# Order of attention tiles, place of the value projection, and one halo GLU unit in a hybrid decoder block

### What does this kernel compute?

```python
h = rmsnorm(x, norm_mix_g)
z, xbc, dt_raw, glu = split(h @ w_in)
y = gated_grouped_rmsnorm(ssd(silu(causal_depthwise_conv(xbc, 4)), dt_raw), z)      # 1024 wide
a, g = split(glu)                                   # 1024 + 1024 columns
u = causal_depthwise_conv(a * sigmoid(g), K=31)     # needs the 30 tokens before
u = silu(layernorm(u))
x = x + concat([y, u]) @ w_out                      # 2048 -> 1024
q = rmsnorm(x, norm_xattn_g) @ w_q
k, v = split(rmsnorm(mem, norm_mem_g) @ w_kv)       # 256 memory tokens
x = x + softmax(q k^T / 16) v @ w_o                 # 4 heads of 256
hf = rmsnorm(x, norm_ffn_g)
x = x + (silu(hf @ w_gate) * (hf @ w_up)) @ w_down  # hidden 2816
out = rmsnorm(x, norm_final_g)
```

### What was edited?

1. The last tile's residual is no longer kept in the ring, stored and read back. `x_res[0]` is loaded with tile 3 of the input (two halves) once the last convolution has been issued, the sum and the square run in it, and attention takes the tiles in the order 3, 0, 1, 2. The store of the result follows that order.
2. In the last tile of `cf` the keys are followed by the first halves (`out_y`) of four output units; the four value units come after the last output unit, and the last two norm sums between them. A query unit waits for each normalized chunk by itself.
3. The load of `x_res[1]` (now tile 0) goes ahead of the stores of tile 2; the memory's load goes behind the second convolution of tile 3 and into another buffer. `wo` is loaded once the values are done, the SwiGLU's first weights after the first queries.
4. The halo GLU (32 columns, computed per channel chunk ahead of each chunk of tile 0) becomes one unit of two banks of 8 x 36 columns, with one tanh, one product and 16 small copies into `u4`; the GLU of tile 0 is spread 1, 2, 2 and 3 chunks over the last four steps instead of 2 each.
5. SyncE no longer signals the ends of the parts; it still waits for them.

```diff
...
     m3.close()
+    TILE = (3, 0, 1, 2)
+    ROLE = (1, 2, 3, 0)
     groups = [(0, 4), (4, 4), (8, 4), (12, 4), (16, 3), (19, 3)]
...
     dw = Ring(5, 3)
-    GLU_AT = {29: (0, 1), 30: (2, 3), 31: (4, 5), 32: (6, 7)}
+    GLU_AT = {29: (0,), 30: (1, 2), 31: (3, 4, "halo"), 32: (5, 6, 7)}
     def glu_ring(m):
...
             for c in GLU_AT.get(g, ()):
-                pe_glu(pe, -1, c)
-                pe_glu(pe, 0, c)
+                if c == "halo":
+                    pe_halo(pe)
+                else:
+                    pe_glu(pe, 0, c)
+    def pe_halo(pe):
+        pe.wait_ge(*l_hh.at(1))
+        for half, (base, loads, freed) in enumerate(((D, l_wgl, s_sgm), (0, l_wa, s_u))):
+            b = dr.next("halo", half)
+            pe.wait_ge(*banks.take(b, freed, 0, "halo"))
+            for c in range(8):
+                pe.wait_ge(*loads[c // 2].at())
+                for kc in range(8):
+                    ins = pe.matmul(pb(b)[:, c * 36:(c + 1) * 36], Wag[:, kc, base + c * 128:base + (c + 1) * 128], hh[:, kc, :], c + kc == 0, c * kc == 49)
+            ins.then_inc(*(s_ga if half else s_gg).inc(0, "halo"))
     def pe_glu(pe, m, c):
         gl = glu_ring(m)
-        h = hT2[m % 2] if m >= 0 else hh
-        n = MT if m >= 0 else 32
         bg = gl.next("g", m, c)
         pe.wait_ge(*l_wgl[c // 2].at())
-        if m >= 0:
-            pe.wait_ge(*l_h2[m % 2].at(m))
-        else:
-            pe.wait_ge(*l_hh.at())
+        pe.wait_ge(*l_h2[m % 2].at(m))
         pe.wait_ge(*banks.take(bg, s_sgm, m, c))
         for kc in range(8):
-            ins = pe.matmul(pb(bg)[:, 0:n], Wag[:, kc, D + c * 128:D + (c + 1) * 128], h[:, kc, :], kc == 0, kc == 7)
+            ins = pe.matmul(pb(bg), Wag[:, kc, D + c * 128:D + (c + 1) * 128], hT2[m % 2][:, kc, :], kc == 0, kc == 7)
         ins.then_inc(*s_gg.inc(m, c))
         for kc in range(8):
-            ins = pe.matmul(pb(ba)[:, 0:n], Wag[:, kc, c * 128:(c + 1) * 128], h[:, kc, :], kc == 0, kc == 7)
+            ins = pe.matmul(pb(ba), Wag[:, kc, c * 128:(c + 1) * 128], hT2[m % 2][:, kc, :], kc == 0, kc == 7)
         ins.then_inc(*s_ga.inc(m, c))
...
             pe.wait_ge(*l_u4[c].at("u", m, 3))
+            pe.wait_ge(*s_u.at(0, "halo copied"))
             pe.wait_ge(*banks.take(b, s_cv, m, c))
...
                 pe.matmul(o, Wob[:, kc, cols], yTt[:, :, kc, :], kc == 0, False)
+        def out_u(m, oc):
+            b = gl.at("o", m, oc)
+            cols = slice(oc * 128, (oc + 1) * 128)
             for kc in range(8):
             ins.then_inc(*s_om.inc(m, oc))
+        def value(mc, hf):
+            b = gl.next("v", mc, hf)
+            pe.wait_ge(*l_wkv[2 + hf].at())
+            pe.wait_ge(*banks.take(b, s_V, mc, hf))
+            for kc in range(8):
+                ins = pe.matmul(pb(b), memT[:, kc, mc * 128:(mc + 1) * 128], wkv[:, kc, D + hf * 512:D + (hf + 1) * 512], kc == 0, kc == 7)
+            ins.then_inc(*s_vmm.inc(mc, hf))
         def x_sum(m, oc):
-            pe_norm_sum(pe, ("xa", m), oc, cvsq[oc % 2][:], s_xsq, MT)
+            pe_norm_sum(pe, ("xa", ROLE[m]), oc, cvsq[oc % 2][:], s_xsq, MT)
         for m in range(4):
...
                 pe_keys(pe)
+                for oc in range(4):
+                    out_y(3, oc)
             for oc in range(8):
-                out(m, oc)
+                if m < 3 or oc >= 4:
+                    out_y(m, oc)
+                out_u(m, oc)
                 if oc >= 2:
                     x_sum(m, oc - 2)
+        for hf in range(2):
+            for mc in range(2):
+                value(mc, hf)
+                if hf == 0:
+                    x_sum(3, 6 + mc)
         for c in range(8):
             pe_q(pe, 0, c)
-            if c < 2:
-                x_sum(3, 6 + c)
+    def x_piece(m, oc):
+        return xp[oc % 4][:] if m < 3 else x_res[0][:, oc, :]
     def pe_norm_sum(pe, key, c, src, sig_sq, n):
             pe.wait_ge(*banks.take(b, s_nln, *key))
-        pe.wait_ge(*sig_sq.at(key[1], c))
+        pe.wait_ge(*sig_sq.at(TILE[key[1]] if key[0] == "xa" else key[1], c))
         pe.matmul(pb(b)[:, 0:n], ones_bf[:], src, c == 0, c == 7).then_inc(*s_nsum.inc(*key, c))
...
             ins.then_inc(*s_kmm.inc(c))
-        for hf in range(2):
-            for mc in range(2):
-                b = gl.next("v", mc, hf)
-                pe.wait_ge(*l_wkv[2 + hf].at())
-                pe.wait_ge(*banks.take(b, s_V, mc, hf))
-                for kc in range(8):
-                    ins = pe.matmul(pb(b), memT[:, kc, mc * 128:(mc + 1) * 128], wkv[:, kc, D + hf * 512:D + (hf + 1) * 512], kc == 0, kc == 7)
-                ins.then_inc(*s_vmm.inc(mc, hf))
     def pe_q(pe, m, c):
         pe.wait_ge(*l_wq[c // 4].at())
-        pe.wait_ge(*s_mul.at("xa", m, 7))
         pe.wait_ge(*banks.take(b, s_q, m, c))
         for kc in range(8):
+            pe.wait_ge(*s_mul.at("xa", m, kc))
             ins = pe.matmul(pb(b), wq[:, kc, c * 128:(c + 1) * 128], hx[m][:, kc, :], kc == 0, kc == 7)
...
                 ln_silu(m, c)
-            if m == 3:
-                for hf in range(2):
-                    for mc in range(2):
-                        act.wait_ge(*s_vmm.at(mc, hf))
-                        act.activation(out=V[:, mc, hf * 512:(hf + 1) * 512], in_=pb(gl.at("v", mc, hf)), func=AF.Copy).then_inc(*s_V.inc(mc, hf))
             for oc in range(8):
                 x_square(m, oc)
+        v_copy(0, 0)
+        act_norm(act, ("xa", 0), MT)
+        v_copy(1, 0)
+        v_copy(0, 1)
+        v_copy(1, 1)
         for c in range(8):
             act_q(act, 0, c)
-            if c == 1:
-                act_norm(act, ("xa", 3), MT)
     def act_norm(act, key, n):
...
             for c in GLU_AT.get(g, ()):
-                dve_glu(dve, -1, c)
-                dve_glu(dve, 0, c)
+                if c == "halo":
+                    dve_halo(dve)
+                else:
+                    dve_glu(dve, 0, c)
+    def dve_halo(dve):
+        i = u_seq[0, "halo"]
+        dve.wait_ge(*s_sgm.at(0, "halo"))
+        dve.wait_ge(*s_ga.at(0, "halo"))
+        dve.scalar_tensor_tensor(out=uh.rearrange("p c n -> p (c n)"), in0=sgm[i % 2][:, 0:288], scalar=1.0, in1=pb(dr.at("halo", 1))[:, 0:288], op0=ALU.add, op1=ALU.mult).then_inc(*s_u.inc(0, "halo"))
+        dve.wait_ge(*s_u.at(0, "halo"))
+        dve.wait_ge(*s_conv.at(7, 11))
+        for gr in range(4):
+            for sh in range(4):
+                ins = dve.tensor_copy(out=u4[32 * sh:32 * sh + 32, :, gr, 0:32], in_=uh[32 * gr:32 * gr + 32, :, 1 + sh:33 + sh])
+        ins.then_inc(*s_u.inc(0, "halo copied"))
     def dve_glu(dve, m, c):
         i = u_seq[m, c]
-        n = MT if m >= 0 else 32
         dve.wait_ge(*s_sgm.at(m, c))
         dve.wait_ge(*s_ga.at(m, c))
-        if i >= 4:
-            dve.wait_ge(*t_us[i % 4].at("u", i - 4))
+        if us_before(i) is not None:
+            dve.wait_ge(*t_us[us_slot(i)].at("u", us_before(i)))
         else:
             dve.wait_ge(*s_conv.at(7, 11))
-        dve.scalar_tensor_tensor(out=us[i % 4][:, 0:n], in0=sgm[i % 2][:, 0:n], scalar=1.0, in1=pb(glu_ring(m).at("a", m, c))[:, 0:n], op0=ALU.add, op1=ALU.mult).then_inc(*s_u.inc(m, c))
+        dve.scalar_tensor_tensor(out=us[us_slot(i)], in0=sgm[i % 2], scalar=1.0, in1=pb(glu_ring(m).at("a", m, c)), op0=ALU.add, op1=ALU.mult).then_inc(*s_u.inc(m, c))
     def dve_cf(dve):
...
             dve.wait_ge(*s_om.at(m, oc))
-            dve.wait_ge(*l_xp[k % 4].at(k))
-            dve.tensor_tensor(out=xp[k % 4][:], in0=xp[k % 4][:], in1=pb(gl.at("o", m, oc)), op=ALU.add).then_inc(*s_fx.inc(m, oc))
+            dve.wait_ge(*(l_xp[k % 4].at(k) if m < 3 else l_x3[oc // 4].at(3)))
+            dve.tensor_tensor(out=x_piece(m, oc), in0=x_piece(m, oc), in1=pb(gl.at("o", m, oc)), op=ALU.add).then_inc(*s_fx.inc(m, oc))
         for m in range(4):
...
                 out(m, oc)
-                if m == 3:
-                    dve_norm(dve, 0, oc)
+        for c in range(8):
+            dve_norm(dve, 0, c)
     def dve_mul(dve, key, c, dst, src, gain, n):
...
         pool.wait_ge(*s_vmm.at(1, 1))
-        pool.wait_ge(*s_t1.at(2, 7, 0))
         for q in range(2):
             pool.dma_start(out=wo[:, :, q * 512:(q + 1) * 512], in_=w_o_v[:, :, q * 512:(q + 1) * 512]).then_inc(*l_wo[q].dma())
+        pool.wait_ge(*s_t1.at(2, 7, 0))
+        pool.wait_ge(*s_qmm.at(0, 7))
         ffn_weights(pool, 0)
...
             for c in GLU_AT.get(g, ()):
-                sp_store_u(sp, -1, c)
-                sp_store_u(sp, 0, c)
-                if c:
-                    sp_load_u(sp, 0, c - 1)
+                if c != "halo":
+                    sp_store_u(sp, 0, c)
+                    if c:
+                        sp_load_u(sp, 0, c - 1)
             if st >= 2 and t + 2 < 8:
...
         if m == 0:
-            sp.dma_start(out=hh[:], in_=hT_d[0][:, :, MT - 32:MT]).then_inc(*l_hh.dma())
```

(84 more changed lines are left out.)

### What does the profiler show before the change?

The page is one execution under the profiler, slowest core; times in us unless marked ns, Lnnn a source line. Parts: engine busy times, 40 slices in busy tenths (PEclk is TensorE's granted clock), DMA queues, the critical chain, the costliest instruction groups (busy, mean ns, idle before and its releaser), DMA issues.

```text
span 1695.2 us, 24030 instructions; the slowest of 8 cores (1667.8 to 1695.2 us)
## 1 busy us (share of the span) xinstructions
PE 1426.8 (84%) x8390; PEld 667.8 (39%) x8390; DVE 772.9 (46%) x1004; ACT 597.5 (35%) x958; POOL 255.2 (15%) x175
## 2 busy tenths in 40 slices
PE   1887898989875669799976848998999999999984
PEld 0343444545543334334332413443444444444431
DVE  4145547788777524132311412554434334334436
ACT  1555555767673424131312304544211111110142
POOL 1253435352325410000000100000000000000000
PEclk9999999999997689999896969999999999999997
DMA  9511211120009159646495792000422222121013
GB/s 173 151 50 39 78 63 59 38 63 38 14 20 176 46 125 180 162 104 173 99 186 139 171 176 100 1 0 1 75 31 45 39 37 38 19 38 20 1 50 149
DMA packets 103429, 134.26 MB, mean 79 GB/s; under 512 B 10128, under 2 KB 72720, under 8 KB 101648
## 3 DMA queue, kind: packets, MB, share of 16 engines
q1 hardware_dynamic: 56784, 93.35, 19.7%
q0 software_dynamic: 46528, 39.36, 16.6%
HBM read 141.04 MB, written 31.00 MB: 101 GB/s over the span
## 4 chain that ended last, share of the span: by engine, by line
PE 57%; DMA 13%; DVE 11%; issue 8%; ACT 8%; SPq 3%; DVEq 0%; POOL 0%; ACTq 0%; POOLq 0%
PE PS L71 57%; DMA xr_s<-sb_xp 6%; DMA u_s<-sb_RA 4%; SPq L95 3%; ACT L77 2%; DVE sb_R L86 2%; DVE sb_Sst L80 1%; DVE sb_RX L80 1%; DMA sb_RA<-xT_prev 1%; ACT sb_R L77 1%; DMA sb_xp<-xT_own 1%; DMA sb_flag<-flag 1%; ACT sb_RB L77 1%; DVE sb_RA L86 1%; DVE sb_t L80 1%
## 5 line engine op out<-in xcount | busy, mean ns | idle before, releaser
L71 PE MATMUL PS<-sb_R 128*128 128x512 bf16 (+3 forms) x2192 | 457.3, 362 | 48.2 <-DVE sb_R L86 17.5
L71 PEld LDWEIGHTS PS<-sb_R 128*128 128x128 bf16 x2192 | 195.8, 100 | 280.8 <-issue 90.6
L77 ACT ACTIVATE sb_sg<-PS 128x512 bf16<-128x512 f32 x88 | 52.5, 597 | 367.5 <-PE PS L71 364.5
L71 PE MATMUL PS<-sb_RA 128*128 128x512 bf16 x592 | 147.6, 387 | 34.5 <-DVE sb_RA L86 15.8
L71 PE MATMUL PS<-sb_aT,sb_R 128*128 128x512 bf16 x704 | 163.7, 390 | 14.2 <-DVE sb_x_res L80 7.1
L80 DVE TENSOR_TENSOR sb_aT<-PS,sb_sg 128x512 bf16<-128x512 f32 x88 | 60.8, 691 | 236.7 <-PE PS L71 230.5
L71 PE MATMUL PS<-sb_R,sb_Wob 128*128 128x512 bf16 x512 | 116.3, 383 | 0.0
L71 PEld LDWEIGHTS PS<-sb_aT,sb_R 128*128 128x128 bf16 x704 | 70.1, 100 | 102.7 <-issue 28.6
L71 PE MATMUL PS<-sb_R,sb_RA 128*128 128x512 bf16 x480 | 107.6, 383 | 3.1 <-DVE sb_R L86 3.1
L77 ACT ACT_TABLE_LOAD x69 | 88.5, 1283 | 40.6 <-DMA sb_flag<-flag 25.1
L80 POOL TENSOR_TENSOR sb_xw<-sb_xdt,sb_ex 128x1024 bf16<-128x1024 bf16 x31 | 67.3, 2170 | 204.2 <-DVE sb_xdt L80 204.2
(11 more groups left out here) (151 smaller groups left out, 1833.2 us busy)
## 6 DMA issues: line engine op xcount, KB each, us to landing
sb_RA<-u_s SPq DMA_DIRECT2D x128, 135.0 KB, 4.2
sb_RA<-xT_prev SPq DMA_DIRECT2D x8, 1024.0 KB, 7.1
sb_RA<-xT_own SPq DMA_DIRECT2D x8, 1024.0 KB, 6.0
sb_xp<-xT_own SPq DMA_DIRECT2D x32, 256.0 KB, 3.2
xr_s<-sb_xp SPq DMA_DIRECT2D x32, 256.0 KB, 3.5
hT_s<-sb_R SPq DMA_DIRECT2D x5, 1024.0 KB, 10.0
yT_s<-sb_ynT SPq DMA_DIRECT2D x16, 256.0 KB, 2.0
sb_R<-hT_s SPq DMA_DIRECT2D x4, 1024.0 KB, 8.5
```

Source lines behind the costliest of these rows:

```text
L71: return Quiet() if self.e is None else self.e.matmul(out=out, lhsT=lhsT, rhs=rhs, start=start, stop=stop)
L77: return Quiet() if self.e is None else self.e.activation(**kw)
```

### How long did it take before?

| | |
|---|---|
| timed, median of 3 | 1685.71 us |
| the profiled execution: its own time / span of its slowest core | 1696.77 us / 1695.2 us |
| span of the eight cores | 1667.8 to 1695.2 us |
| TensorE busy (matmuls) | 1426.8 us, 84% |
| VectorE / ScalarE / GpSimd busy | 772.9 / 597.5 / 255.2 us |
| one add `xp<-xp,PS` on VectorE / one square `cvsq<-xp` on ScalarE | 688 / 630 ns |
| a store `xr_s<-xp` / a load `xp<-xT_own` of 256 KB, median to landing | 3.5 / 3.2 us |
| chain that ended last, 540 to 1075 us: stores of `xp` to `xr_s` | 20.6% |

### What was predicted before the run?

TensorE was taken to bound the kernel where fed, but to wait at both joints the change touches. Terms minus 20, minus 2, minus 4 and plus 7 gave minus 19 us: 1667 us, range 1657 to 1678.

### What happened to the run time?

The edit cost 1.0% of the run time.

The changed kernel takes 1705.31 us, the median of 4 runs (1703.92 to 1708.73), against 1686.72 us of the kernel before beside it: ratio 1.0103, 95% interval 1.0078 to 1.0129. It is slower by 1.0%. The profiled execution took 1705.55 us, with a span of 1704.0 us on its slowest core (1677.1 to 1704.0 over the cores).

A forecast was written before the change was run, and what follows sets the result against it.

The forecast's parts named there:

- Tile 3's residual out of the ring: Before the queries: of 24.4 us of TensorE waits about 20 go, plus 2 from faster first query matmuls.
- The end of the SSD part: One real unit (3.6 us) fills the 8.56 us tanh wait, SyncE's signal goes; net of added work, minus 4 us.
- The 2 MB load of `x_res[1]` ahead of tile 2's stores: Tile 2's output: this load replaces 0.5 MB of memory ahead of the stores, TensorE waits for that chain; plus 7 us.
- The strongest way to the other side: Tile 2's stores and last tile's input queue behind weights, 12 us each; last step's GLU costs 5: 1690 us; slower 0.03.

The follow-up runs named there:

- the halo part alone: Kernel before with one halo unit, GLU chunks spread 1, 2, 2, 3, shorter `u_d` rows and SyncE out of the first barrier only: 1704.27 us, ratio 1.0113.

### Why was the prediction wrong?

The forecast was 1667 us, 19 us faster, and the kernel took 1705 us, 1.0% slower. Two edits stood in its sum at nothing and cost some 22 us each: the shorter rows of a scratch tensor, which came with the halo part that was counted at minus 4 us, and the later issue of the SwiGLU's first weights, just ahead of the barrier behind the queries. The gains that the sum did have came.

The first cause is one line that the forecast never priced: the change shortens the rows of the scratch tensor of the gated values `u` in device memory from 4160 to 4096 B. With that line alone undone the changed kernel took 1683.1 us (ratio to the kernel before 0.9971 in place of 1.0103), and with the rows of the kernel before made 8192 B long it took 1727.8 us (ratio 1.019, 1.0086 to 1.0293). With 4096 B rows a store of `u` landed after 5.3 us and a load after 4.9 us, against 4.3 and 4.2 us before (medians of the cores' medians in the tiles' stretch; 3.6 and 3.8 with the line undone). SyncE issues these and the residual ring's transfers in one order; the ring's first store of a tile lands late (11.1 us in place of 6.8 in the second tile on core 1), its next load starts late, and TensorE waits for the ring. The three stages with an output in them took 95.6, 88.7 and 113.4 us, against 89.1, 82.1 and 109.7 with the line undone. The Trainium skill, page "DMA: Bandwidth & Descriptors", section "Latency and other measured facts", states for copies of 16 KiB per partition that row pitches at large powers of two slow a DMA, with full rate still at 512 KiB, a loss from 2 MiB up, and no help from 192 B of padding. Here, with pieces of about 1 KiB, the loss is there at 4 KiB and 8 KiB, and 64 B more per row remove it, so for this access the measurement decides against those thresholds. The page infers that the rows' streams fall on the same channels of the memory; no run here shows that.

The second cause is the barrier at the end of the convolution part. The change makes GpSimd issue the SwiGLU's first weights (3 MB) only after the last query matmul, and still ahead of its own signal for the end of the part. On the slowest core that signal came 22 us later, when the last of these weights had landed, and over the cores TensorE stood 21.5 to 24.9 us in front of the first attention scores. With the issue moved just behind the barrier, at the same time in the run, the kernel took 1685.3 us (ratio 0.9974), and the wait was 1.3 us. The same one wait added to the kernel before brought a wait of 22.4 to 25.0 us there and made it 0.6% slower. The forecast's text does not mention this edit. Before, the last of them was issued at 964.2 us and landed 47.6 us later, at 1011.8, while the queries ended at 1031.5: the same barrier found nothing under way.

The forecast's own terms, one by one:

- Tile 3's residual out of the ring, minus 22 us: right. The stage from the last convolutions to the first query went from 75.7 to 53.3 us, 22.4 us. The first query unit is paced by the normalized chunks as foreseen: seven of its matmuls start 0.66 us apart where those of an output unit start 0.23 us apart, 3 us in all against the 3.5 that were counted.
- The end of the SSD part, minus 4 us: right in sign and too small, and its mechanism did not hold. With the row length undone the first tile's LayerNorm sums end 9.7 us earlier. A real unit was to run in the wait of 8.56 us for a tanh; that wait is still there, 7.9 to 9.9 us over the cores. With the halo unit and its new spread but SyncE in the barrier, the first convolution starts 7.9 us earlier than before, 4.0 us of it less idle time of TensorE and the rest less time in matmuls: the gain is in other waits and in the many small halo units that are gone. SyncE's absence from the barrier, which was counted as part of the gain, is worth nothing: alone it gave a ratio of 1.0006 (0.9978 to 1.0035), as TensorE then stands 6.2 us in the first tile for the last store of `y`. GpSimd now issues the output weights ahead of that store instead of behind it, and it lands after 8.0 us in place of 3.9 (core 1).
- The 2 MB load of `x_res[1]` ahead of tile 2's stores, plus 7 us: right in mechanism. That stage took 113.4 us in place of 105.7, and in the kernel with the weights behind the barrier, taking this load to a later place brought it from 115.1 to 106.3. The 7.7 us match the forecast by luck, though, since nearly half of them are the row length's: with the line undone the stage took 109.7 us, 4.0 more than before. On the time of the slowest core the load's cost was not resolved (ratios 0.9974 and 0.9954, intervals overlapping).
- The strongest way to the other side was named as tile 2's stores, the last tile's input and the last step's GLU, 1690 us. That was not how it came: no add of tile 3 waited for its input in the traces of the slowest and of the fastest core, and the end of the SSD part came 15.5 us earlier, not later.

That the terms in front of the queries and at tile 2's output were sound is shown by the changed kernel with its halo edits and SyncE's first signal as before, and with the weights behind the barrier: 1667.4 us, ratio 0.9884 (0.9857 to 0.9911). That this is the forecast's own number is partly luck, as the forecast had 4 us of the halo part in it and this kernel has none. The changed kernel with both causes removed and the halo unit kept was not run. If the two ratios add, 1.0103 - 0.0132 - 0.0129 = 0.984, about 1660 us; that is an estimate.

Two things stay open. It was not separated whether GpSimd's drain waits for the landing itself or for its own work on these transfers, which may end at nearly the same time: both fit a signal that came 0.5 to 0.6 us behind the last landing on every core. And the slow rows were seen through stores and shifted loads together; which of the two directions suffers by itself was not tried.

### What carries over to other kernels?

Read a diff's allocation lines like its schedule. A scratch tensor whose rows become exactly 4096 B apart cost this kernel as much as its best idea gained, and landing times by tensor, before against after at equal size, found it.

At a barrier ask for each engine what it has issued just ahead of its signal. Transfers that GpSimd issues there belong behind the barrier, or far enough ahead to land within the work that is left. Taking an engine out of a barrier can let another engine's large transfers start ahead of a small one that the next step waits for; here that took the whole gain back.

### What did the runs show of the hardware that was not expected?

- Rows 4096 or 8192 B apart in device memory slowed stores of 128 KB in pieces of 1024 B per row from 3.2 to 5.6 and 6.0 us, and loads of 135 KB from 3.8 to 5.1 and 5.0 us (medians on core 1), while the medians of the ring's stores and loads beside them stayed at 3.4 and 3.2 us. Single cores differ: in the kernel before, with rows of 4160 B, the store's median is 3.2 to 5.2 us over the cores; with 8192 B it is 5.2 to 6.3 us.
- A drain on GpSimd behind its DMA issues signalled 22.3 us after the last issue, when that transfer of 1 MB had landed (21.8 us), and on all eight cores 0.5 to 0.6 us behind the landing. The issues themselves had taken 0.8 to 0.9 us each.
- A store of 256 KB issued 1.1 us behind the start of a 4 MB load by GpSimd landed after 8.0 us, and after 3.9 us where the load was issued 3.0 us behind it (core 1, only SyncE's part in the barrier changed).
- With the halo part alone, and so with the short rows, the cores spread: the slowest core stood 32.4 us behind the fastest on average in place of 18.7 us, and the time, which is that of the slowest, grew twice as much as the median core's (17 against 8.4 us).
